# Dilated stage: the search's threshold kept as float bits, the next candidate formed at the end of a bit, and GpSimd's subtraction begun one tile later

### Which function is being tuned?

```python
def indexer_topk(iq, iw, ik_all, q_pos, k_top):
    dots = jnp.einsum('bqhd,bld->bqhl', iq, ik_all, preferred_element_type=jnp.float32) * IDX_DIM ** -0.5
    score = jnp.einsum('bqhl,bqh->bql', jax.nn.relu(dots), iw.astype(jnp.float32) * IDX_HEADS ** -0.5)
    key_pos = jnp.arange(ik_all.shape[1])
    score = jnp.where(key_pos[None, None, :] <= q_pos[None, :, None], score, -jnp.inf)
    _, idx = lax.top_k(score, k_top)
    return idx
...
def dilated_group_attend(q, k_rows, v_rows, q_rows, dilation, n_steps):
    key_rows = q_rows[:, None] - dilation * jnp.arange(n_steps + 1)[None, :]
    valid = key_rows >= 0
    ...
    s = jnp.einsum('bqhd,bqjhd->bqhj', q, k, preferred_element_type=jnp.float32) * HEAD_DIM ** -0.5
    s = jnp.where(valid[None, :, None, :], s, -jnp.inf)
    lse = jax.nn.logsumexp(s, axis=-1)
    p = jnp.exp(s - lse[..., None]).astype(v.dtype)
    return jnp.einsum('bqhj,bqjhd->bqhd', p, v), lse
```

### What was edited?

The threshold is kept as the bits of a float, so that a candidate is the prefix with one bit flipped and serves the scans directly. The next candidate is formed at the end of a bit; the conversion to the ordered integer is done once, after the last bit. Apart from this, GpSimd's subtraction for tile n+1 is issued after `rotated` of tile n and ahead of the window copies, where before the subtraction for tile n+2 was issued behind them.

```diff
-    ints = sb("search_ints", [P, 4, NT - 2], I32)
-    cand, flip, level, keep = [ints[:, n] for n in range(4)]
+    ints = sb("search_ints", [P, 3, NT - 2], I32)
+    flip, level, keep = [ints[:, n] for n in range(3)]
...
             for n in range(N):
                 pool.wait_ge(rotated, n + 1)
+                if n and n + 1 < N:
+                    rest_part(n + 1)
                 b, c = n // 3, n % 3
                 copy_window(2, b, *((0, 6), (6, 11), (11, 16))[c])
                 if c:
                     copy_window(2 - c, b, 0, 16)
-                if n + 2 < N:
-                    rest_part(n + 2)
...
-            ch.do(dve.memset(prefix, -2**31))
+            ch.do(dve.memset(prefix, -1))
...
-            ch.link(dve.memset(bit[:], -2**31))
-
-            def search(part_no):
-
-                if part_no == 0:
-                    ch.link(dve.tensor_tensor(cand[:], prefix, bit[:].broadcast_to([P, NT - 2]), ALU.bitwise_xor))
-
-                    ch.link(dve.tensor_scalar(flip[:], cand[:], 31, 0x7fffffff, ALU.arith_shift_right, ALU.bitwise_and))
-                    ch.link(dve.tensor_tensor(level[:], cand[:], flip[:], ALU.bitwise_xor))
+            ch.link(dve.memset(bit[:], -1))
+            ch.link(dve.tensor_tensor(level[:], prefix, bit[:].broadcast_to([P, NT - 2]), ALU.bitwise_xor))
+
+            def search(turn):
+                step, part_no = turn
...
-                    ch.do(dve.tensor_scalar(bit[:], bit[:], 1, None, ALU.logical_shift_right))
-                    ch.link(dve.copy_predicated(prefix, keep[:], cand[:]))
+                    if step:
+                        ch.do(dve.tensor_scalar(bit[:], bit[:], 1, None, ALU.logical_shift_right))
+                    else:
+                        ch.do(dve.memset(bit[:], 2**30))
+                    ch.link(dve.copy_predicated(prefix, keep[:], level[:]))
+                    if step < 31:
+                        ch.link(dve.tensor_tensor(level[:], prefix, bit[:].broadcast_to([P, NT - 2]), ALU.bitwise_xor))
+                    else:
+                        ch.link(dve.tensor_scalar(flip[:], prefix, 31, 0x7fffffff, ALU.arith_shift_right, ALU.bitwise_and))
+                        ch.link(dve.tensor_tensor(prefix, prefix, flip[:], ALU.bitwise_xor))
...
-            order = iter([0, 1, 2] * 32)
+            order = iter([(step, part_no) for step in range(32) for part_no in range(3)])
```

### What does the profiler show before the change?

One profiled execution on the slowest core, in us unless ns is written; L12 is line 12 of the kernel. 1 busy time (PEld: TensorE's weight loads), 2 busy tenths in 40 slices (PEclk: granted clock), 3 DMA queues, 4 the chain that ended last, 5 costly groups with the idle time before them and its releaser, 6 DMA issues. The chain is left out here.

```text
span 1731.2 us, 26405 instructions
## 1 busy us (share of the span) xinstructions
PE 1440.6 (83%) x9116; PEld 1134.3 (66%) x9132; DVE 1113.6 (64%) x2264; ACT 690.2 (40%) x1313; POOL 237.5 (14%) x229
## 2 busy tenths in 40 slices
PE   5999659989989778888669999989955999999910
PEld 2887227877768634556559999978844777776700
DVE  3542769898998846685653223248765777777648
ACT  2210465464555324444180110032213666666534
POOL 0442712222222110000300000000001101100031
PEclk8998779999989979899679999999965999999965
DMA  9230356475655474502530101132116688962254
GB/s 364 79 106 24 101 214 213 172 262 193 213 171 180 159 263 151 150 20 55 225 160 34 67 33 54 61 138 98 62 58 231 232 304 353 343 228 97 85 194 161
DMA packets 79794, 273.01 MB, mean 158 GB/s; under 512 B 12923, under 2 KB 46620, under 8 KB 69324
## 3 DMA queue, kind: packets, MB, share of 16 engines
q1 hardware_dynamic: 63108, 173.07, 28.2%
q0 software_dynamic: 11840, 81.82, 13.8%
q10 hardware_dynamic: 4752, 16.91, 2.4%
HBM read 235.41 MB, written 80.34 MB: 182 GB/s over the span
## 5 line engine op out<-in xcount | busy, mean ns | idle before, releaser
L1246 DVE TENSOR_SCALAR_CACHE_REDUCE hits<-scores,search_ints 128x384 bf16<-128x384 f32 (+2 forms) x192 | 171.2, 942 | 1.3 <-DVE pb L110 0.2
L2802 DVE TENSOR_TENSOR w_moe_rest<-w_moe,w_moe_high 128x1024 fp32r<-128x1024 f32 x128 | 151.6, 1221 | 20.7 <-ACT w_moe_high L2730 17.0
L123 PE MATMUL ps<-h_high,w_mix_high 128*128 128x344 f32 x384 | 126.8, 330 | 20.1 <-DVE h_t_rest L2100 12.4
L2730 ACT CAST w_moe_high<-w_moe 128x1024 fp32r x128 | 131.5, 1046 | 15.4 <-PE ps L125 10.2
L2647 POOL DMA_INDIRECT moe_rows<-h_rows,moe_tokens x32 | 32.7, 1020 | 741.4 <-DVE moe_tokens L2794 730.9
L124 PE MATMUL ps<-w_b_rest,hb_high 128*128 128x512 f32 (+1 forms) x384 | 131.4, 342 | 0.0
L2114 DVE TENSOR_TENSOR prod<-sig,ps 128x688 f32<-128x688 f32 x24 | 20.9, 871 | 165.0 <-ACT sig L2074 164.7
L124 PE MATMUL ps<-h_t_rest,w_mix_high 128*128 128x344 f32 x384 | 125.3, 326 | 0.0
L125 PE MATMUL ps<-h_high,w_mix_rest 128*128 128x344 f32 x384 | 125.0, 326 | 0.0
L2695 PE MATMUL ps<-w_moe,moe_hid_t 128*128 x256 | 115.1, 592 | 1.3 <-ACT moe_y L2749 1.3
L123 PE MATMUL ps<-w_moe_high,moe_rows_high 128*128 128x512 f32 x256 | 103.4, 404 | 0.0
(11 more groups left out here) (454 smaller groups left out, 3693.0 us busy)
## 6 DMA issues: line engine op xcount, KB each, us to landing
w_moe<-w_moe SPq DMA_DIRECT2D x16, 2048.0 KB, 9.4
win_s<-win POOLq DMA_DIRECT2D x16, 1279.4 KB, 6.8
w_ada_late<-w_ada_late SPq DMA_DIRECT2D x16, 1024.0 KB, 5.0
w_moe<-w_moe SPq DMA_DIRECT2D x16, 1024.0 KB, 9.7
slot_rows<-moe_y ACTq DMA_DIRECT2D x32, 512.0 KB, 7.7
xb<-x_tiles SPq DMA_DIRECT2D x24, 512.0 KB, 6.1
win_s<-win POOLq DMA_DIRECT2D x8, 1535.2 KB, 7.4
w_mix<-w_mix SPq DMA_DIRECT2D x8, 1408.0 KB, 6.1
```

Of the source, the lines that this page charges most:

```text
L123: nc.tensor.matmul(out, w_high, x_high, start=start, stop=False)
L1246: ch.do(dve.tensor_scalar(hits[j % 2][:, 0:w], k.scores[:, k.score_off[j]:k.score_off[j] + w], level[:, j:j + 1].bitcast(F32), 0.0, ALU.is ...
L2730: nc.scalar.copy(w_hi[:, c, :], w[:, bass.ds(at + c * UW, UW)]).then_inc(hi_ready, 1)
L2802: dve.tensor_tensor(w_lo[:, c, :], w[:, bass.ds(at + c * UW, UW)], w_hi[:, c, :].bitcast(F32), ALU.subtract)\
```

### How fast was the old version?

| | us |
|---|---|
| median of 3 runs | 1736.82 |
| profiled execution, its own time | 1733.0 |
| its span in the trace | 1731.2 |
| TensorE matmul busy | 1440.6 (83%) |
| VectorE busy | 1113.6 (64%) |
| ScalarE busy | 690.2 (40%) |
| GpSimd busy | 237.5 (14%) |

### Did it help?

New time over old: 0.9927, so faster.

| | before | after |
|---|---|---|
| median, 7 runs each | 1730.52 us (1728.53 to 1741.82) | 1719.42 us (1717.06 to 1728.35) |
| ratio | | 0.9927, 95% interval 0.9906 to 0.9948 |
| span of the profiled execution | 1731.2 us | 1726.5 us |

What follows compares the result with a forecast made beforehand. The prediction saw the dilated stage held by tiles passing between TensorE and a late VectorE. At most 22.4 us of waits plus perhaps 2 us, less 9 us for the moved subtraction, net about 15 us: 1722 us, range 1708 to 1739.

Steps and rivals of the forecast that it cites:

- the likeliest case: Whole kernel: time within 1% of before, chance 0.49, against 0.43 for faster and 0.08 for slower by over 1%.
- VectorE's saving: Dilated stage, threshold search: two of three linked operations go from 31 bits and delays beside GpSimd's subtraction end, 31 us.
- The first mis-sized term: Dilated stage: TensorE's waits before the transposes of the probabilities, 19.2 us, and for the copy of the transposes, 3.2 us.
- The second: The two changes of group: perhaps 2 us of TensorE's 11.1 us go, the rest mostly ScalarE and VectorE work that stays.
- The third: Dilated stage: GpSimd's 2.4 us subtraction, begun after the rope, delays the next products 0.7 us in some 13 tiles, 9 us.
- the opposite case: Subtraction holds TensorE 1.2 us in all 22 tiles, 26 us, giving about 1755 us; slower by over 1% had chance 0.08.

### Why was the prediction right, and where its sizes were off?

The time, 1719.4 us against a forecast of 1722 within 1708 to 1739, and the likeliest case, a change within 1%, came as predicted. That the two times lie only 2.6 us apart is in part luck: the forecast took 15 us off 1736.82, the median of three runs before, and the seven runs of the comparison have 1730.52 as theirs; 15 us off that would have been 1715.5. The main cause of the gain is that TensorE waits less in the dilated stage: 22.4 us instead of 34.9, since VectorE does 29.8 us less there and comes earlier to the maxima, the rope and the subtraction that splits the next group's weights. The stage became 11.3 us shorter, and 10.5 us in a second execution; the kernel 12.6 us by the ratio (8.7 in a second comparison on another chip).

- VectorE's saving was forecast at 31 us: two of three candidate operations of a bit go, and the operations that waited beside GpSimd's subtraction return to about 0.17 us. It measured 29.8 us (310.4 to 280.6 us busy). The mechanism was right too: the comparison with the count fell from 413 to 171 ns in the mean.
- Where the saving comes from: fewer operations and the end of the collision with GpSimd's subtraction were tried apart. With the new search but the subtraction in its old place, VectorE lost 19.5 and 18.9 us in two executions, the stage 8.4 and 5.7 us, the kernel 0.22% and 0.24%. With all old operations kept, moved to the end of a bit, and the subtraction after the rope, VectorE lost 19.5 us as well, the stage 6.4 us, the kernel 0.11% with an interval that reaches no change. With the subtraction moved and the search untouched, VectorE lost 7.6 us, the stage 5.8 us, the kernel 0.37%. Neither the removed work nor the collision is the cause alone. On VectorE they overlap (a removed operation can't be held up), and both were needed for the 11 us; the gains of the two edits by themselves, 0.37% and 0.22 to 0.24%, add up to about 0.6%, where the whole change gave 0.73% and 0.50%.
- The first mis-sized term: the prediction counted 22.4 us of waits, for the probabilities and for the transposes, as caused by VectorE. With the search left out altogether 12.6 us of such waits are there, 6.1 us at the last tile alone, so only about 10 were to be had. The change took 10.9 (22.4 to 11.5), and 9.3 in a second execution.
- The second: of the 11.1 us that TensorE waits at the two changes of group for VectorE to subtract the rest of the next weights, the prediction had "perhaps 2 us" go and called most of it work that stays. The wait fell by 4.4 us, since VectorE reaches that work sooner, and with no search at all by 9.1 us, to 2.0: most of it was VectorE's lateness.
- The third: the subtraction between rope and next products was to cost 0.7 us in some 13 tiles, 9 us. TensorE waited for it in 4 tiles, never over 0.7 us, 2.1 us in all. Elsewhere TensorE had its own work after the rope (the products of v and the transposes), and the 2.4 us were covered: beside one subtraction, at 519.91 to 522.31 us, it formed v without a pause. For the same reason the opposite case, 26 us on the path, did not come.
- So the sum was 22.4 + 2 with 9 against it, net about 15; measured in the stage it was 10.9 + 4.4 with 2.1 against it and 0.7 us more at the products of the values, 12.5 us. The first term was 11.5 us too large and the cost 6.9 us too large, so the errors largely cancelled, and that is luck too. The whole has a bound: with all the search's work gone, 215 us of VectorE's, the stage became only 18.4 us shorter, as TensorE's matmuls fill 319 of the 343 us that remain.

What stays open: the kernel's time does not follow the dilated stage to the microsecond. With the operations moved the stage gave 6.4 us and the runs 1.9. Its 12 runs had a mean granted clock of 0.8977 against 0.9013 in the runs of before on the same chip; a line through these 23 runs of before gives 0.84 us per 0.001, so by this estimate the lower clock would stand for about 3 us. The runs of the new search with the subtraction in its old place had 0.8989 on that chip, so the lower clock does not belong to the moved operations alone; there the stage gave 5.7 us and the runs 4.2. Why it was lower was not tried.

### What carries over to other kernels?

When an engine that serves another is relieved, count as gain only the waits that would vanish with its whole work gone: a wait at the last tile or behind a chain of dependent steps stays. Leaving that work out in a trial run gives this bound directly, and here it was 18.4 us where a reading of the waits gave 24.4. It is a bound on the stage, not on each wait: the wait for the probabilities was 10.1 us without the search and 7.4 us with the change. An operation on a second engine that holds up short operations of the first is best put where the first has operations that are not held up; here this took both a move of GpSimd's subtraction and a move of the short operations, and the one without the other left a part of the collision or shifted it.

### What did the runs show of the hardware?

Beside GpSimd's subtraction of two SBUF operands (2.35 to 2.42 us), VectorE's short operations on six columns that began during it lasted until it ended: up to 1.87 us for the comparison, 2.19 us for the predicated copy, 2.37 us for the exclusive or, each about 0.16 to 0.17 us otherwise. For the exclusive or in the kernel before (ns, shortest, median, longest):

```profile
L1239 DVE TENSOR_TENSOR search_ints<-thresholds,bit x32: 143/166/2367, 261.4 to 590.9; 128x6 int32<-128x6 int32 x32
```

The scans with an accumulator (0.87 and 1.00 us for 640 and 768 columns) and the copy out of PSUM (0.42 us) kept their lengths beside it. The shift of one column began beside a subtraction only with the new search and the subtraction in its old place, once in each of two executions, and took its usual 0.15 us. The Trainium skill, "SBUF — State Buffer", section "Who interferes with whom", says that a VectorE instruction with two SBUF inputs, or in a mode that uses both ports, is blocked in full by a GpSimd instruction that started first and reads SBUF, and that the form of tensor_scalar that also writes its accumulator is not among those. The traces agree for the exclusive or, with two inputs in SBUF (held up to 2.37 us), and for the scans (never held up); in which mode the comparison ran no trace shows.

The attention behind the dilated stage, the same instructions in every kernel, took between 209.2 and 218.4 us from one execution to the next, at a mean granted clock of 0.92 in the shortest and 0.87 in the longest, between TensorE's two levels, 1.2 and 2.4 GHz. That spread, 9 us, is almost as large as the gain of the change, which is seen only by comparing stages and by many runs.
